# Hybrid decoder block: the transposes of the two halo blocks, three pieces of products later

**Profiler page.** How to read it: one execution, slowest core, us unless ns; L and a number is a source line. 1 busy time by engine, 2 the same in 40 slices (tenths; PEclk the granted TensorE clock), 3 DMA queues, 4 the chain that set the end, 5 groups by cost and what they waited for, 6 DMA issues and landing times.

```text
span 1631.7 us, 33211 instructions; the slowest of 8 cores (1622.2 to 1631.7 us)
## 1 busy us (share of the span) xinstructions
PE 1543.4 (95%) x12112; PEld 952.2 (58%) x12112; DVE 639.8 (39%) x1161; ACT 989.5 (61%) x1398; POOL 66.7 (4%) x109
## 2 busy tenths in 40 slices
PE   5899999989999899999999999989999999999999
PEld 2455555558888687777777776644444444444444
DVE  3565555541353533313313334565452251341321
ACT  5777777769999798888798886832141140230220
POOL 0000000000000000000100001001100000000000
PEclk9999999999999999999999999999999999999999
DMA  9446666326645542434652125475480211302002
GB/s 286 121 121 144 154 143 162 104 50 156 130 103 120 117 119 51 98 79 107 173 130 92 40 74 196 152 247 173 142 277 27 91 40 52 103 1 78 27 20 72
DMA packets 65262, 186.47 MB, mean 114 GB/s; under 512 B 23040, under 2 KB 23680, under 8 KB 62720
## 3 DMA queue, kind: packets, MB, share of 16 engines
q1 hardware_dynamic: 60272, 154.86, 30.8%
q0 software_dynamic: 4832, 29.50, 9.7%
HBM read 178.17 MB, written 48.37 MB: 139 GB/s over the span
## 4 chain that ended last, share of the span: by engine, by line
PE 77%; ACT 9%; DMA 6%; issue 4%; DVE 4%; SPq 0%; ACTq 0%; DVEq 0%; POOL 0%; POOLq 0%
PE psum L173 77%; ACT arena L173 9%; DVE arena L173 4%; DMA arena<-w_gc 2%; DMA arena<-xkv 1%; DMA arena<-wch 1%; DMA arena<-w_uc 1%; DMA wch<-arena 1%; DMA arena<-wub 0%; SPq L173 0%; ACTq L163 0%; DVEq L163 0%; POOL arena L173 0%; SPq L163 0%; POOLq L163 0%
## 5 line engine op out<-in xcount | busy, mean ns | idle before, releaser
L173 PE MATMUL psum<-arena 128*128 128x129 bf16 (+3 forms) x12112 | 1543.4, 287 | 84.9 <-DVE arena L173 49.8
L173 PEld LDWEIGHTS psum<-arena 128*128 128x128 bf16 x12112 | 952.2, 98 | 675.7 <-issue 155.4
L173 ACT ACTIVATE arena<-psum,arena 128x1024 bf16<-128x1024 f32 (+4 forms) x708 | 643.9, 958 | 147.1 <-PE psum L173 135.0
L173 ACT ACTIVATE arena<-psum 128x512 bf16<-128x512 f32 (+1 forms) x292 | 167.0, 595 | 375.7 <-PE psum L173 350.2
L173 DVE SCALAR_TENSOR_TENSOR arena<-psum,arena 128x512 bf16<-128x512 f32 (+1 forms) x240 | 169.0, 710 | 247.9 <-ACT arena L173 160.3
L173 ACT ACTIVATE arena<-arena 128x1 f32<-128x1 f32 (+4 forms) x314 | 172.6, 563 | 60.3 <-DMA arena<-xkv 22.3
L173 DVE TENSOR_TENSOR arena<-arena 128x512 bf16<-128x512 f32 (+6 forms) x213 | 142.8, 687 | 106.9 <-DMA arena<-w_gc 36.1
L173 DVE COPY arena<-psum 128x1024 bf16<-128x1024 bf16 (+5 forms) x162 | 97.2, 603 | 152.1 <-PE psum L173 149.8
L173 DVE SCALAR_TENSOR_TENSOR arena<-arena,psum 128x512 f32<-128x512 f32 x64 | 43.7, 687 | 191.5 <-PE psum L173 160.0
L173 DVE TENSOR_TENSOR arena<-psum,arena 128x512 f32<-128x512 f32 x32 | 22.1, 692 | 196.0 <-PE psum L173 196.0
L173 DVE TENSOR_SCALAR arena<-arena 128x1024 bf16<-128x1024 f32 (+4 forms) x123 | 61.3, 501 | 39.2 <-ACT arena L173 33.5
(11 more groups left out here) (9 smaller groups left out, 10.8 us busy)
## 6 DMA issues: line engine op xcount, KB each, us to landing
arena<-xkv SPq DMA_DIRECT2D x64, 512.0 KB, 5.2
arena<-wch SPq DMA_DIRECT2D x32, 768.0 KB, 4.9
w_b<-w POOLq DMA_DIRECT2D x32, 512.0 KB, 6.3
arena<-w_b SPq DMA_DIRECT2D x32, 512.0 KB, 10.0
arena<-x1s SPq DMA_DIRECT2D x32, 512.0 KB, 4.5
arena<-w_gc SPq DMA_DIRECT2D x16, 512.0 KB, 5.6
arena<-xkv SPq DMA_DIRECT2D x32, 256.0 KB, 4.7
x1s<-arena POOLq DMA_DIRECT2D x32, 256.0 KB, 3.2
```

The lines of the kernel that those rows point to most:

```text
L173: return lambda e: getattr(e, name)(*a, **k)
```

**Starting point.**

- time, median of 3 runs: 1639.56 us (1634.87 to 1643.62)
- the profiled execution: own time: 1633.25 us
- its span, slowest core (5); all cores: 1631.7 us; 1622.2 to 1631.7 us
- granted TensorE clock, by core: 0.995 to 0.999
- busy share of the span: TensorE matmul, ScalarE, VectorE, GpSimd: 95%, 61%, 39%, 4%
- chain that ended last: TensorE, ScalarE, DMA, VectorE: 77%, 9%, 6%, 4%

**Reference program.**

```python
D_MODEL = 1024; BATCH = 2; SEQ = 8192; N_HEADS = 4; HEAD_DIM = 64; V_DIM = 128

h = rmsnorm(x, norm1_g)
u, q, k, v, gl = jnp.split(h @ w_in, splits, axis=-1)
ya = causal_multiscale_pool(u, pool_w, pool_scale) @ w_branch_a   # trailing windows 2, 4, 8, 16
q = rmsnorm(q.reshape(B, S, N_HEADS, 2, HEAD_DIM), q_norm_g)
k = rmsnorm(k.reshape(B, S, N_HEADS, 2, HEAD_DIM), k_norm_g)
yb = differential_attention(q, k, v, lam, lambda_init, subln_g) @ w_branch_b
g = jax.nn.sigmoid(gl + gate_b).reshape(B, S, 2, D)
x = x + (g[:, :, 0] * ya + g[:, :, 1] * yb) @ w_out
x = x + jnp.square(jax.nn.relu(rmsnorm(x, norm2_g) @ w_ff1)) @ w_ff2
```

**Patch.** In the last group the transposes of the two halo blocks, with their copies, are placed behind pieces 5 and 7 of the products in place of pieces 2 and 4. The statistics stay at pieces 0 and 2, and the scales behind pieces 1 and 3.

```diff
             else:
                 A[5] = both(A[5], zero_qz)
                 A[6] = both(A[6], lambda: make_qz(0, 3, 0))
-                sched_AB(A, NH, NHB, [0, 2], [2, 4])
+                sched_AB(A, NH, NHB, [0, 2], [5, 7])
         flush_pend(0)
```

**Outcome.** New time over old: 0.996, so close to no change.

The kernel with the transposes placed later took 1630.82 us in the median of 14 runs, against 1638.88 us for the kernel before in 14 runs beside them; the ratio is 0.996, 95% interval 0.9946 to 0.9975. The change is 0.4% faster: within half a per cent, as the prediction had as likeliest, and at 1630.82 us near the fast end of its range. The profiled execution took 1633.7 us, with spans from 1616.1 to 1632.2 us (before: 1622.2 to 1631.7 us).

What follows compares the result with a forecast made beforehand. TensorE was taken to be held by a loop through ScalarE and VectorE at the projections' end. 3.5 + 0.8 - 0.7 = 3.6 us, less part of below 1 us, about 3 to 4.5 us; predicted 1635.5 us, range 1630 to 1641.

Steps and rivals of the forecast that it cites:

- Both waits for the scale go, 3.5 us: End of the projections: TensorE's waits of 1.93 and 1.54 us before the halo blocks' transposes should go, 3.5 us.
- Half the low clock comes back, 0.8 us: Behind the first wait, clock 0.59: full clock would give 2.4 us, a core keeping its clock nothing; 0.8 us counted.
- Given back: the first block's copy, 0.7 us, and ScalarE late for one or two sums, below 1 us: Last piece: copy between clears and cast costs 0.68 us, the 1.78 us wait stays; ScalarE late for sums, below 1 us.
- The gain reaches the end: Attention behind the projections is bound by TensorE and ScalarE, waits for nothing fixed in time, so the gain should carry through.
- The rival, that the waits only move and VectorE's tail grows: End of projections: ScalarE paces the sums, copies lengthen VectorE's tail by 2 x 0.68 us, about 1641 us; slower given 0.05.

**Why the prediction was right.**

The main cause of the measured gain: the eight transposes of each halo block stood so early in TensorE's row that TensorE waited for the block's scale, 1.93 us for the first and 1.54 us for the second, while ScalarE then ran out of products; placed three pieces later they wait for no scale. In the stretch from the start of the last projection group to attention's first exponential, TensorE's waits fell from 6.23 to 3.28 us on a core that kept its clock, and the stretch from 22.46 to 19.51 us. Four of eight cores had also lost their clock behind the first wait (granted clock 0.50), and with the change none did. In the mean of the cores the stretch went from 23.28 to 19.51 us, 3.77 us.

**Both waits for the scale go, 3.5 us.** Right, 1.93 + 1.54 = 3.47 us. With only the first block's transposes placed later, the wait of 1.93 us merely moved to the second block and 0.42 us was won; with only the second's, 2.14 us where the clock held, but seven of eight cores lost their clock. So the whole gain needs both.

**Half the low clock comes back, 0.8 us.** Right in size: 0.82 us in the mean of the cores; on each of the four that had lost its clock the block behind the wait took 1.68 us longer. That it was half of the cores holds for the one profiled execution, and the forecast took the half without a count of cores: in the run with only the second block moved, which has the same work up to that wait, seven of eight fell. The half was in part luck. With eight products put into the first wait, and nothing else changed, all eight cores took 22.46 us. The granted clock in the stretches of 2 us is 0.50 or 1.00 where it doesn't change within one, which is 1.2 and 2.4 GHz. The Trainium skill's page "TensorE: Matmul & The Clock Gate", Part 1, calls these the engine's only two states of its activity monitor, low after idleness and high after activity; these rows agree. No single wait of TensorE in this stretch was longer than 1.93 us. On each core that fell a wait of 0.76 to 0.98 us, one product of 0.38 us and the wait of 1.93 us stood together; some cores with the same waits kept their clock.

**Given back: the first block's copy, 0.7 us, and ScalarE late for one or two sums, below 1 us.** Half right. ScalarE is late for one sum, 0.97 us. But the wait for VectorE, which was to stay at 1.78 us, fell to 1.33 us although the copy now stands in it, and it moved from the last piece of products to the second block's transposes, which need the PSUM bank that the copy empties. Together 0.97 - 0.45 = 0.52 us were given back, where 0.7 us and a part of the 1 us were counted; the step that was mis-sized is this one. With it the terms add up to what was measured: 3.47 - 0.52 + 0.82 = 3.77 us. That VectorE's row sets this end is shown: with the two clears given to GpSimd the wait went and the stretch fell by a further 1.64 us. The two clears start 1.08 us apart. The Trainium skill's page "VectorE: DVE Perf Modes", section "Zero memsets can be issued as uint32 (trn2)", says that a clear takes one cycle for each element of whatever type, so that these 1,024 elements of 2 bytes could be cleared as 512 of 4 bytes. At the 0.96 GHz that the Trainium skill's page "Trainium Kernel Development and Optimization", section "NeuronCore Architecture", gives for VectorE, 1,024 cycles are 1.07 us, an estimate. The 1.08 us from start to start agree with it; the row of one clear shows 0.91 us as busy, which is less. The form with 4 bytes was not run here.

**The gain reaches the end.** Right. With 17 unused products put ahead of attention, so that the stretch was as long as before (23.34 us), the time was that of the kernel before, ratio 0.9997 (0.9987 to 1.0006).

**The rival, that the waits only move and VectorE's tail grows.** It fell. It holds only where the first block alone is moved: then the wait moves to the second. With both moved, ScalarE's gap ahead of the last logarithm shrank from 2.55 to 0.20 us, and VectorE's later work moved forward with it: on core 0 its second clear began 14.79 us after the start of the stretch in place of 18.33 us.

**The size of the whole.** The forecast took 4.1 us off a time of 1639.56 us, though its own terms come to 3.6 us less a part of 1 us. The stretch gives 3.77 us, and the two kernels timed beside each other once more gave 3.72 us in the mean span of the cores and a ratio of 0.998 (0.997 to 0.999). The first comparison had 0.996 (0.9946 to 0.9975), that is 4.1 to 8.9 us. The two intervals meet from 0.997 to 0.9975, and 3.77 us in 1632 is 0.9977, just outside the first. Where the surplus of the first comparison came from stays open; behind the stretch the cores took 1278.26 us in the mean before, and 1276.80 and 1278.33 us in two profiles after, so no trace shows as much gained there. It lies on the side of the kernel before, whose medians in the three comparisons were 1638.88, 1632.95 and 1633.45 us, a spread of 5.9 us, more than the change is worth; the changed kernel had 1630.82 and 1629.74 us. So it was partly luck that the time, 1630.82 us, came out within the range: it lies 0.82 us above the lower end of 1630 us, and the 1639.56 us from which the forecast started are 6 us above the later medians of the kernel before.

**What to carry to other kernels.**

When an engine that works in order waits for a short side chain, place what depends on the chain behind work that is ready, for all of the blocks that go through it: moved alone, the first block here handed its wait to the second. Look at what the idle time does to the clock, core by core: at this place half the cores paid 1.5 to 1.7 us on top of the 1.93 us wait. Cut the stretch out of every core's trace and compare its length; it was the same to 0.03 us on all cores after the change, where the time of a whole run moved by more than the gain.

**What the runs showed of the hardware.**

- Of eight cores with the same wait of 1.93 us, and 0.76 to 0.98 us of waiting shortly ahead of it, four lost their clock behind it and four kept it; with only the second block moved, seven of eight lost it. With eight products in the wait none did, and none in the four traces in which both blocks are moved.
- GpSimd cleared a tile of 128x1024 bf16 in 0.95 us, VectorE in 0.91 us, so the clears could be handed over at no loss (the profile's spans on GpSimd are rough). The two rows of GpSimd, on core 3 of the kernel with the clears moved:

```profile
331.68 0.95 POOL L173 MEMSET arena<- 128x1024 bf16 x1 [76.79 <-ACT arena L173]
336.76 0.95 POOL L173 MEMSET arena<- 128x1024 bf16 x1 [4.13 <-ACT arena L173]
```
